# Prompt attention heads and decode samples: one merged stage in place of two loops

### What is the reference?

```python
s = jnp.einsum('bqhd,bkhd->bhqk', qi, k).astype(jnp.float32) * scale
s = jnp.where(k_pos[None, None, None, :] <= pi[None, None, :, None], s, -jnp.inf)
p = jax.nn.softmax(s, axis=-1).reshape(B, B_HEADS, 2, QB, s.shape[-1])
a = p[:, :, 0] - lam * p[:, :, 1]
return jnp.einsum('bhqk,bkhe->bqhe', a.astype(v.dtype), v)
```

### What does the change do?

The two loops become one. Pair p works on prompt head p and, between its pieces, on the keys and scores of sample p and on the probabilities and values of sample p - 1; the first pair has no values and the last sample's values follow alone. The loops are written out on four engines; SyncE keeps one.

- Banks: prompt scores 0 and 1, turned probabilities and outputs of all blocks bank 2, key half-pages 3 (even) and 7 (odd), the sample's scores, probabilities and outputs 4 to 6.
- Prompt scores read `QT` and `KTp` directly, 64 partitions for each m; `QZ` and its placing on GpSimd go. The causal mask and the new keys' mask are added by a product of the identity with the mask. The factor 0.125 is put on the queries where `turned` copies them.
- The first term's 1/l0 is applied by turning the probabilities with a product against a diagonal `dg` that GpSimd scales (`scales`); `p_mix` is one pass. `values` yields the output already turned, so `turn`, `om` and one copy go.
- The sample's probabilities are not normalised; `d_od` scales the output.
- Four places for key pages (`KRING`) instead of eight; `KT` has its own place, and `Vr` keeps eight. SyncE asks for all keys and for sample 0's values, ScalarE for the later values, in two groups of four a pair (`v_page`).

The core of the diff: the removed functions are left out (they are printed above), and of the new ones those that only copy a bank or transpose.

```diff
+KRING = 4
...
+        Kr = at(o, KRING, D)
+        QD, QD_all = at(o + KRING * D, 2, 144), at(o + KRING * D, 288)
+        sel = at(o + KRING * D + 288, ST)
...
+            def k_page(s, j, dyn):
+                page(cache_k, Kr[:, j % KRING], ld_kp[j], bass.ds(NPG * s + j, 1) if dyn else slice(NPG * s + j, NPG * s + j + 1),
+                     k_tr if dyn or s or j >= KRING else None, 2 * NPG * s + (2 * (j - KRING) + 2))
...
+            def pair_pages(p, more, dyn):
+                for j in range(KRING, NPG):
+                    k_page(p, j, dyn)
+                if more:
+                    for j in range(KRING):
+                        k_page(p + 1, j, dyn)
...
+            def prompt_scores(p, qt):
+                n = (qt + 1) * P
+                pe.wait_ge(pex, 4 * p + (qt + 4))
                 for m in range(2):
+                    r = slice(64 * m, 64 * m + 64)
+                    mm(PS[:, m, 0:n], QT[r, one_of(p), qt * P:(qt + 1) * P].rearrange("p a n -> p (a n)"),
+                       KTp[r, one_of(p), 0:n].rearrange("p a n -> p (a n)"), True, False)
+                for m in range(2):
+                    last = mm(PS[:, m, n - P:n], ident, C[:, C_CAUSAL:C_CAUSAL + P], False, True)
                 last.then_inc(psc, 1)
             def turn_probs(p, qt):
+                pe.wait_ge(pam, 4 * p + (qt + 5))
+                pe.wait_ge(pdg, 4 * p + (qt + 1))
+                pe.wait_ge(poe, 4 * p + (qt + 4))
                 for kt in range(qt + 1):
+                    last = mm(PS[:, 2, kt * P:(kt + 1) * P], Am[qt % 2][:, kt * P:(kt + 1) * P], dg[qt % 2])
                 last.then_inc(pat, 1)
             def values(p, qt):
+                pe.wait_ge(pae, 4 * p + (qt + 5))
                 for kt in range(qt + 1):
+                    last = mm(PS[:, 2, 0:P], Vp[:, kt, one_of(p, P)],
+                              ATm[qt % 2][:, kt * P:(kt + 1) * P], kt == 0, kt == qt)
                 last.then_inc(ppv, 1)
+            def turn_pages(s, first, h0, n):
+                for h in range(h0, h0 + n):
+                    j = h // 2
                     if h % 2 == 0:
                         pe.wait_ge(ld_kp[j], 16 * s + 16)
+                    if not (first and h < 2):
+                        pe.wait_ge(k_evD if h % 2 else k_evA, NPG * s + j)
                     for c in range(4):
                         q = 4 * (h % 2) + c
+                        last = tr(PS[:, K_BANK[h % 2], c * P:(c + 1) * P], Kr[:, j % KRING, q * P:(q + 1) * P])
                     last.then_inc(k_tr, 1)
+            def d_scores_mm(s, parts):
+                for c in parts:
+                    if c == 1:
+                        pe.wait_ge(d_q, s + 1)
+                        pe.wait_ge(k_evA, NPG * s + NPG)
+                        pe.wait_ge(k_evD, NPG * s + NPG)
+                    if c == 2:
+                        pe.wait_ge(d_o, s + 1)
+                        mm(PS[:, 6, 0:ST], ident, C[:, C_NEW + ST * s:C_NEW + ST * (s + 1)], True, False)
                     for r in range(2):
                         for j in range(4):
                             q = 4 * r + j
                             rhs = KT[:, q, c * 512:(c + 1) * 512] if c < 2 else KTn[:, q, :]
+                            last = mm(PS[32 * j:32 * j + 32, 4 + c, 0:512 if c < 2 else ST],
+                                      QD_all[:, 32 * q:32 * q + 32], rhs, r == 0 and c < 2, r == 1)
+                    if c == 2:
+                        last.then_inc(d_sc, 1)
...
+            def d_values(s, steps):
+                if 0 in steps:
+                    pe.wait_ge(d_pe, 2 * s + 2)
+                for j in steps:
                     k = P if j < NPG else ST
                     if j < NPG:
                         pe.wait_ge(ld_vp[j], 16 * s + 16)
                     v = (Vr[:, j, :] if j < NPG else Vn[0:ST, :]).rearrange("p (r g e) -> p r g e", r=2, g=4)
                     for g in range(4):
+                        last = mm(PS[32 * g:32 * g + 32, 4, 0:2 * P].rearrange("p (r e) -> p r e", r=2),
                                   PTd[0:k, j, 32 * g:32 * g + 32], v[:, :, g, :], j == 0, j == NPG)
                     last.then_inc(d_pv, 1)
...
+            def pair(p, s):
+                first = s is None
+                prompt_scores(p, 0)
+                turn_pages(p, first, 0, 4)
+                if not first:
+                    d_turn_probs(s)
+                for qt in range(1, NT):
+                    prompt_scores(p, qt)
+                    turn_pages(p, first, 4 * qt, 2)
+                    turn_probs(p, qt - 1)
+                    turn_pages(p, first, 4 * qt + 2, 2)
+                    values(p, qt - 1)
+                    if not first:
+                        if qt < 3:
+                            d_values(s, range(0, 4) if qt == 1 else range(4, NPG + 1))
+                        else:
+                            d_select(s)
+                d_scores_mm(p, (1,))
+                turn_probs(p, NT - 1)
+                d_scores_mm(p, (0, 2))
+                values(p, NT - 1)
+            pair(0, None)
+            for p in range(1, H):
+                pair(p, p - 1)
+            d_turn_probs(NS - 1)
+            d_values(NS - 1, range(NPG + 1))
+            d_select(NS - 1)
...
+            def p_max(p, qt):
+                dve.wait_ge(psc, 4 * p + (qt + 5))
+                V.tensor_reduce(nmx[:, qt, :], PS[:, 0:2, 0:(qt + 1) * P], AX.X, ALU.max, negate=True).then_inc(pmx, 1)
+            def p_mix(p, qt):
                 n = (qt + 1) * P
+                dve.wait_ge(pex, 4 * p + (qt + 5))
+                V.reciprocal(rl[:, qt, :], lsum[:, qt, :]).then_inc(p_rl, 1)
+                dve.wait_ge(p_rl, 4 * p + (qt + 1))
+                link(V.scalar_tensor_tensor(cmix[:, qt:qt + 1], lsum[:, qt, 0:1], nlam, rl[:, qt, 1:2], ALU.mult,
+                                            ALU.mult))
+                dve.wait_ge(pat, 4 * p + (qt + 3))
+                V.scalar_tensor_tensor(Am[qt % 2][:, 0:n], Pm[qt % 2][:, 1, 0:n], cmix[:, qt:qt + 1],
+                                       Pm[qt % 2][:, 0, 0:n], ALU.mult, ALU.add).then_inc(pam, 1)
...
+            def d_max(s):
                 dve.wait_ge(d_sc, s + 1)
+                V.tensor_reduce(dnm, d_scores, AX.X, ALU.max, negate=True).then_inc(d_mx, 1)
...
+            def pair(p, s):
+                first = s is None
+                if not first:
+                    d_max(s)
+                p_max(p, 0)
+                k_odd(p, 0)
+                k_odd(p, 1)
+                p_mix(p, 0)
+                for qt in range(1, NT):
+                    if not first and qt == 1:
+                        d_rl(s)
+                        d_pe_copy(s)
+                    if not first and qt == 3:
+                        d_od(s)
+                    p_max(p, qt)
+                    k_odd(p, 2 * qt)
+                    k_odd(p, 2 * qt + 1)
+                    p_mix(p, qt)
+                    p_out(p, qt - 1)
+                if not first:
+                    d_out(s)
+                p_out(p, NT - 1)
             dve.wait_ge(lam_ok, 1)
             rows = ident.rearrange("p (j r m t) -> p j r m t", j=4, r=2, m=2)
             for r in range(2):
                 link(tt(sel[:, 32 * r:32 * r + 32].rearrange("p (j t) -> p j t", j=4), rows[:, :, r, 0, :],
                         rows[:, :, r, 1, :], ALU.add))
+            pair(0, None)
+            for p in range(1, H):
+                pair(p, p - 1)
+            d_max(NS - 1)
+            d_rl(NS - 1)
+            d_pe_copy(NS - 1)
+            d_od(NS - 1)
+            d_out(NS - 1)
...
+                    f(dst[:, 4 * c:4 * c + 4, t * P:(t + 1) * P], src, ACT.Copy, scale=1.0 if r < 10 else 0.125
+                      ).then_inc(kt_ev, 1)
...
+            def p_exp(p, qt):
                 n = (qt + 1) * P
+                act.wait_ge(pmx, 4 * p + (qt + 1))
+                act.wait_ge(pam, 4 * p + (qt + 3))
                 for m in range(2):
+                    last = f(Pm[qt % 2][:, m, 0:n], PS[:, m, 0:n], ACT.Exp, bias=nmx[:, qt, m:m + 1],
+                             accum_out=lsum[:, qt, m:m + 1])
                 last.then_inc(pex, 1)
...
+            def v_page(s, j):
+                idx = act.value_load(pages[0:1, NPG * s + j:NPG * s + j + 1], min_val=0, max_val=cache_v.shape[0] - 1)
+                act.wait_ge(d_pv, (NPG + 1) * (s - 1) + j + 1)
+                act.dma_start(Vr[:, j, :], cache_v[bass.ds(idx, 1)].rearrange("a p h d -> p (a h d)")
+                              ).then_inc(ld_vp[j], 16)
...
+            def pair(p, s):
+                first = s is None
+                if not first:
+                    act.wait_ge(d_sc, s + 1)
+                k_even(p, 0)
+                if not first:
+                    d_exp(s)
+                p_exp(p, 0)
+                k_even(p, 1)
+                for qt in range(1, NT):
+                    if not first and qt == 1:
```

(80 more changed lines are left out.)

299 lines of the change are left out of this document (74 added, 225 removed).

### What did one profiled run look like?

How to read it: one execution, slowest core, us unless ns; L and a number is a source line. 1 busy time by engine, 2 the same in 40 slices (tenths; PEclk the granted TensorE clock), 3 DMA queues, 4 the chain that set the end, 5 groups by cost and what they waited for, 6 DMA issues and landing times.

```text
span 2314.7 us, 39428 instructions
## 1 busy us (share of the span) xinstructions
PE 2012.3 (87%) x14754; PEld 1864.3 (81%) x14754; DVE 1084.9 (47%) x1816; ACT 692.0 (30%) x1028; POOL 888.8 (38%) x751
## 2 busy tenths in 40 slices
PE   6999778788676999999997998777885999999995
PEld 4999777787573999999996997445552999999995
DVE  3997155555317254253445514675442255253343
ACT  3444233333114333122222221333334243122220
POOL 3555223212104755454566231010000665455454
PEclk9999897897777999999997999888997999999998
DMA  4233100000303332322221331205993232222211
GB/s 111 65 80 82 33 1 0 0 0 0 100 1 91 92 94 74 91 84 79 87 77 45 110 114 44 103 0 199 392 352 109 76 100 83 82 82 82 82 55 45
DMA packets 241681, 196.51 MB, mean 85 GB/s; under 512 B 7363, under 2 KB 221509, under 8 KB 241355
## 3 DMA queue, kind: packets, MB, share of 16 engines
q1 hardware_dynamic: 233548, 166.20, 23.8%
q10 hardware_dynamic: 8064, 29.36, 3.2%
HBM read 183.01 MB, written 12.53 MB: 84 GB/s over the span
## 4 chain that ended last, share of the span: by engine, by line
PE 69%; DVE 15%; issue 6%; ACT 4%; POOL 3%; DMA 1%; DVEq 0%; ACTq 0%; SPq 0%; POOLq 0%
PE PS L581 64%; DVE f L1088 6%; PE PS L584 5%; ACT f L1591 2%; DVE f L1085 2%; DVE f L1196 2%; POOL f L1961 1%; DVE f L1468 1%; POOL f L1938 1%; ACT f L1594 1%; DVE PS L1088 1%; DVE f L1194 1%; DMA f<-in_a_conv_w 1%; ACT L1591 0%; DVE f L1525 0%
## 5 line engine op out<-in xcount | busy, mean ns | idle before, releaser
L581 PE MATMUL PS<-r,r 128*128 128x288 f32 (+1 forms) x10080 | 1330.8, 294 | 29.4 <-DVE r L1088 22.6
L581 PEld LDWEIGHTS PS<-r,r 128*128 128x128 f32 x10080 | 1321.1, 189 | 36.4 <-issue 26.4
L1088 DVE TENSOR_TENSOR f<-PS,f 128x512 f32<-128x512 f32 (+9 forms) x464 | 228.0, 516 | 602.0 <-PE PS L581 549.7
L1594 ACT ACTIVATE r<-f 128x1024 fp32r<-128x1024 f32 (+3 forms) x264 | 262.1, 1001 | 590.3 <-PE PS L581 453.1
L2089 POOL TENSOR_TENSOR r<-f,r 128x1024 fp32r<-128x1024 f32 x128 | 311.8, 2440 | 314.0 <-ACT r L1594 314.0
L581 PE MATMUL PS<-f,f 128*32 128x256 f32 (+11 forms) x1904 | 299.5, 412 | 76.2 <-ACT f L1591 22.9
L584 PE MATMUL PS<-f,f 128*128 128x128 f32 (+6 forms) x1266 | 205.9, 313 | 144.6 <-DVE f L1088 44.6
L581 PEld LDWEIGHTS PS<-f,f 128*128 128x128 f32 (+3 forms) x1904 | 194.1, 179 | 160.0 <-issue 106.7
L584 PEld LDWEIGHTS PS<-f,f 128*128 128x128 f32 (+6 forms) x1266 | 165.8, 163 | 191.8 <-issue 56.8
L1938 POOL TENSOR_TENSOR f<-f,f 128x512 f32<-128x512 f32 (+2 forms) x155 | 157.4, 1032 | 372.0 <-DVE f L1088 175.8
L1594 ACT ACTIVATE f<-PS 128x512 f32<-128x512 f32 (+3 forms) x243 | 134.6, 561 | 397.6 <-PE PS L584 211.5
(11 more groups left out here) (64 smaller groups left out, 693.1 us busy)
## 6 DMA issues: line engine op xcount, KB each, us to landing
f<-in_f_w_up SPq DMA_DIRECT2D x88, 512.0 KB, 3.9
f<-in_cache_k SPq DMA_DIRECT2D x64, 512.0 KB, 5.4
f<-in_cache_v ACTq DMA_DIRECT2D x56, 512.0 KB, 5.6
f<-in_a_w_in SPq DMA_DIRECT2D x32, 512.0 KB, 4.2
f<-in_f_w_down SPq DMA_DIRECT2D x32, 512.0 KB, 4.0
f<-in_w_kv SPq DMA_DIRECT2D x8, 1024.0 KB, 5.6
out<-f SPq DMA_DIRECT2D x13, 512.0 KB, 3.3
f<-in_f_w_down SPq DMA_DIRECT2D x16, 384.0 KB, 3.4
```

Source lines behind the costliest of these rows:

```text
L581: return nc.tensor.matmul(out, lhsT, rhs, start=start, stop=stop)
L1088: return V.tensor_tensor(out, a, b, op)
L1594: return A.activation(out, in_, ACT.Copy)
```

### What were the times without the change?

| | us |
|---|---|
| median of 3 runs (lowest to highest) | 2315.88 (2312.33 to 2316.99) |
| the profiled execution's own time | 2316.68 |
| its span, first to last instruction | 2314.70 |
| tensor engine busy, share of the span | 2012.3, 87% |
| vector, scalar, GpSimd engine busy | 1084.9, 692.0, 888.8 |
| mean granted clock of the tensor engine | 0.924 of full |

### What happened to the run time?

New time over old: 0.9712, so faster.

The changed kernel takes 2247.45 us (median of four runs, 2246.67 to 2249.40) against 2314.12 us for the kernel before beside it: ratio 0.9712, interval 0.9695 to 0.9729, faster by 67 us where 47 were forecast. It lies in the range. The profiled execution took 2247.35 us with a span of 2245.5.

A forecast was written before the change was run, and what follows sets the result against it. Prompt heads were bound by latency, decode samples by DMA; merged, TensorE's work would set a pair. 31 + 7 x 33.5 + 14.3 = 279.8 us against 326.2 gave 2269 us, range 2234 to 2307.

The forecast's parts named there:

- four waits: TensorE idle at pair start 0.7, key page 4 0.7, values(1) 0.7, values(2) 0.8: together 2.9 us a pair.
- the DMA floor: Sixteen pages of 512 KB need 21.5 us of DMA a pair, which stops mattering if a pair is longer.
- signs of being wrong: Score halves one behind the other; idle TensorE mostly ended by ScalarE or VectorE's output copies; clock well under 0.95; key-page waits.
- The clock rival: Granted clock stays at the prompt stretch's 0.82: pair 38 us, first 36, about 2306 us; chance 0.11.
- the rival in which everything hides: Changes of shape and waits hide: pair 27.5 us, first 27, about 2223 us; chance 0.06.
- The bank 2 rival: One bank for turned probabilities and outputs serialises the prompt: pair 43 us, first 34, about 2339 us; chance 0.09.
- first pair: Pair without values: 24 us of work, 4.7 of waiting, 2 of stalls, 31 us.
- last sample: Alone at the end: 16.0 us less mask addition (0.3) and normalising (1.43), 14.3 us.
- Changes of shape: Fourteen added switches a pair between TensorE's 32-column pieces, halves and whole array, 0.3 us each: 4.2 us.
- The 26.1 of work: TensorE's products and transposes in one pair at full clock, score halves running together: 26.1 us; 28.4 if one behind the other.
- Half clock: Moments of TensorE at half clock: 0.3 us a pair, from 21.5 a sample against the shortest 21.2.
- Costs set at nothing: Work on VectorE (about 17 of 33.5 us), ScalarE (about 22), GpSimd diagonals (0 to 0.6 each) and key-page loads, taken as covered.

The follow-up runs named there:

- the unpaired run: The changed kernel's operations, banks and rings, but all prompt heads first and all samples behind: 2422.3 us, 1.0465 of the kernel before.
- the turned copy first: Changed kernel with values through SyncE, and ScalarE copying the turned block ahead of the next block's exponentials: 2236.73 us, 0.9667 of the kernel before.
- eight variants: The eight follow-up runs, each an edit or combination of edits starting from the changed kernel: 2230.31 to 2422.3 us.
- the causal mask alone: Changed kernel with VectorE adding the causal mask in PSUM instead of mask products on TensorE: 2248.81 us, 0.9725 of the kernel before.
- values through SyncE: Changed kernel with SyncE, not ScalarE, asking for the value pages of samples 1 to 7, between key pages: 2246.77 us, 0.9721 of the kernel before.

### Why was the prediction right, and where it was off?

The case that was forecast came: TensorE's queue paces a pair, the score halves run together, four waits stand where they were placed, the DMA floor is under the pair. Of its signs of being right, one stretch, TensorE's nine tenths and the two groups of requests came; the maxima are 31.0 us apart and not 32 to 35. One of its signs of being wrong came as well, idle TensorE mostly ended by ScalarE. It could not tell: the forecast's own sum put three of its four waits to ScalarE, and all four together are 1.8 us of 31. The clock rival falls (1.00 and not 0.82), and so does the rival in which everything hides (a pair of 31.0 and not 27.5). The bank 2 rival needs 40.1 and idle time ended by output copies, of which there is none; its mechanism is real, as the unpaired run suggests, but the sample's work covers it.

The sizes, us:

| term | forecast | measured |
|---|---|---|
| first pair | 31 | 30.7 (1433.8 to 1681.8 less seven of 31.04) |
| pairs 2 to 8, each | 33.5 | 31.04 |
| last sample | 14.3 | 12.2 |
| stage | 279.8 | 260.2 |
| profiled execution | 2270.3 | 2247.35 |

- **First pair: right by luck.** TensorE waited 2.6 us there for pages and not 4.7, and 1.4 for other things and not 2; but the clock granted up to 1444.0 us was 0.51, and the work taken as 24 us at full clock kept TensorE busy for 26.7. The misses cancel to 30.7.
- **Changes of shape: the term most off.** I took 0.3 each, the wait of a weight load. Two fewer gave back 0.29, so 0.15 each, and 0.20 is left over between half scores and mask. Fourteen at 0.16 are 2.3 and not 4.2. The row misled: in the changed kernel's timeline a weight load waits 0.41 at 1544.57 while no idle time of TensorE is shown, so the wait of a load is not time lost. The 26.1 of work was not measured part by part; with 2.3 it is 28.4, and the pair with the turned copy first shows TensorE busy for 28.43 of its 29.33 us. That is no proof: with the same products the changed kernel's pair shows 29.11 of 31.00, so the time shown as busy holds some waiting.
- **The waits.** 2.9 forecast; 1.8 shown, and 31.04 - 28.4 = 2.6 as a difference: the size was nearly right. Their causes were right for one of four. The wait at the pair's start I put down to VectorE's order and to the one bank per parity; VectorE's copies end none, and what ends it is a copy by a ScalarE that had been idle, so the bank is what is left. I put values(1) and values(2) down to the held queue, by way of late exponentials. Moving the requests took away 0.61 a pair, the wait at page 4; the order of exponentials and turned copy, which the change also chose, was the rest.
- **Half clock.** 0.3 a pair forecast; the granted clock was 1.00, so nothing. The decode loop's 0.96 was not a measure for it.
- **The last sample.** I took 1.43 for the normalising. From the maximum to the turning 2.24 went (4.86 to 2.62), since the second maximum, its joining and the reciprocal leave the path as well. Most of the rest is clock: the turning took 1.20 us and not 2.18, at 1.00 in place of 0.50.
- **Outside the stage** 3.4 us more went ahead of it, in code that the change hardly touches (it begins at 1433.8 and not 1437.2). VectorE's waits there for the weights `in_b_w_q` and `in_w_kv` are 66.6 us and not 69.7. In the eight variants, with one code ahead of the stage, its last copy of `turned` starts anywhere from 1432.5 to 1435.7, so the 3.4 may be no more than the difference of two runs.
- **Costs set at nothing** stayed hidden: VectorE was busy for 15.6 of 31.0 us (17 forecast), ScalarE's requests came in two groups of 3.5 and 3.6 (4.4 forecast), and from the second pair on no page of keys or values ended a wait of TensorE (the profile page's landing times, 5.4 us for keys and 6.7 for values, lie under the pair). The diagonals on GpSimd came out above their bound, 0.69 to 1.10 us, and still hid.

The DMA share is 0.75 and not 0.65: the same sixteen pages in a pair of 31.0 and not 33.5 give 0.70; the rest isn't explained.

The Trainium skill, TensorEngine Tiling (Array Packing), Key Properties, says that tiles work independently; the trace agrees: two halves of 512 columns took 1.06 us together, and one alone 1.05. The same section says that a change of tiling mode drains the engine; the runs here put the cost at some 0.15 to 0.2 us, as an estimate.

Still open is the clock of the last sample. In six of the variants, which leave its turning and values as they were, it ran slower than in the changed kernel (turning 1.74 to 2.18 us for 1.20; in the run with the causal mask alone 1.20 again). At 2.18 the clock granted over the turning is 0.50 (values through SyncE), at 1.20 it is 1.00; why it falls in some runs I can't say from these traces. It took back some 1 to 2 us of each gain.

### What carries over to other kernels?

When one loop waits on latency and the next on DMA, try weaving them before tuning either: a head and a sample came down from 38.6 us in the loops as they stood to 31, and pairing took 54 us of the same operations to 31, which paid for banks and rings that were worse by themselves. Then the tensor engine's queue is the budget, and what is behind it on the engines that free its banks (a copy behind exponentials, a copy behind page requests) is what is left to gain; here that order was worth 10 us more. Before moving work off the full engine, see what queues behind it on the other one: the causal mask on VectorE saved TensorE 1.5 us a pair (1.85 by my sum), gave nothing alone, and 0.45 at most once ScalarE's waits were gone.

### What was not expected of the hardware?

GpSimd's 128x128 scaling took longer the longer VectorE's mix beside it was. Timeline of the changed kernel:

```profile
1530.97 0.35 DVE L1484 SCALAR_TENSOR_TENSOR f<-f,f 128x128 f32<-128x128 f32 x1
...
1550.01 0.75 DVE L1484 SCALAR_TENSOR_TENSOR f<-f,f 128x512 f32<-128x512 f32 x1
...
1550.13 1.10 POOL L2132 TENSOR_SCALAR f<-f,f 128x128 f32<-128x128 f32 x1
```

Beside mixes of 0.35, 0.49, 0.62 and 0.75 us it took 0.69, 0.83, 0.96 and 1.10: each time it ends 0.46 to 0.48 us after the mix does, as if most of it waited for VectorE. No run here tries why. The other surprise is the granted clock of 0.55 in the unpaired prompt loop, with TensorE shown busy for 156 of 220 us: the same products are granted 1.00 when a sample's lie between them.
